# RG-LRU stage of a four-layer decoder trunk: another order of the products, the norms and the gate, and the prompt's state stored in rows

## The edit

- The gate product and its gelu of step k move from step k-1's place into step k's; the x product is still two steps ahead. The order on TensorE within a step is x(k+2), two output products, gate(k+1), r(k+1), two output products, i(k+1); the output products of a tile are made in twos, over the first two steps of the next tile.
- The gated outputs no longer overwrite the normed input: groups 1 to 3 have a buffer `y` of their own. The gate buffer is single instead of double.
- The norms are made a tile ahead: that of tile 1 before the loop, that of tile t+2 with its squares in step 2 of tile t and the rest in step 3.
- The prompt's last three convolution inputs lie as three more columns behind the samples' rows, its last state as one more column behind the samples' states. They are transposed with them and leave as rows of the same buffers; the four transfers of single elements are gone. VectorE adds the residual in twos.

```diff
     r_Wx = lay("WxBD", [128, 8, 128], BF16)
-    r_halo = lay("halo", [128, 8, 3], F32)
-    r_hcar = lay("hcar", [128, 8], F32)
-    r_halo_s = lay("halo_s", [128, 8, NSEQ * 3], F32)
+    r_rows = lay("rows", [128, 8, NSEQ * 3 + 3], F32)
+    r_halo = r_rows[:, :, NSEQ * 3:NSEQ * 3 + 3]
+    r_halo_s = r_rows[:, :, 0:NSEQ * 3].rearrange("p c (b j) -> p c b j", j=3)
     r_h0s = lay("h0s", [128, 8, NSEQ], F32)
-    r_convs_o = lay("convs_o", [128, 8, NSEQ * 3], F32)
-    r_hs_o = lay("hs_o", [128, 8, NSEQ], F32)
+    r_hs_o = lay("hs_o", [128, 8, NSEQ + 1], F32)
+    r_hcar = r_hs_o[:, :, NSEQ]
     r_xn = [lay("xnTb%d" % i, [128, 8, 512], BF16) for i in range(2)]
     r_y0 = lay("y0", [128, 2, 2, 512], BF16)
-    r_gate = lay("gate", [128, 2, 2, 512], F32)
+    r_y = lay("y", [128, 6, 512], BF16)
+    r_gate = lay("gate", [128, 2, 512], F32)
     r_xc = lay("xc", [128, 2, 2, 512], F32)
...
         begin(sp, "mix1")
-        sp.wait_ge(a_full, rg_a("norm", 1))
+        sp.wait_ge(a_full, rg_a("x", 1))
         sp.dma_start(out=r_stin[0][:48, :], in_=I["st_conv"][:, :]).then_inc(s_rst, 16)
         sp.dma_start(out=r_stin[1][:16, :], in_=I["st_h"][:, :]).then_inc(s_rst, 16)
-        sp.wait_ge(s_hx, 1)
-        with nc.allow_non_contiguous_dma(reason="small state out"):
-            for k in range(3):
-                sp.dma_start(out=O["conv_p"][k].rearrange("(c p) -> p c", p=128), in_=r_halo[:, :, k]).then_inc(s_rdma, 16)
-            sp.dma_start(out=O["h_p"].rearrange("(c p) -> p c", p=128), in_=r_hcar[:]).then_inc(s_rdma, 16)
         sp.wait_ge(ry_free, rg_out(3, 7) + 2)
         sp.dma_start(out=O["conv_s"], in_=r_stin[0][:48, :]).then_inc(s_rdma, 16)
+        sp.dma_start(out=O["conv_p"], in_=r_stin[0][48:51, :]).then_inc(s_rdma, 16)
         sp.wait_ge(ry_free, rg_out(3, 7) + 4)
         sp.dma_start(out=O["h_s"], in_=r_stin[1][:16, :]).then_inc(s_rdma, 16)
-        sp.wait_ge(s_rdma, 96)
+        sp.dma_start(out=O["h_p"].unsqueeze(0), in_=r_stin[1][16:17, :]).then_inc(s_rdma, 16)
+        sp.wait_ge(s_rdma, 64)
         sp.sem_inc(s_stage, 1)
...
             Wg, Wx = w_ready(wb0), w_ready(wb0 + 1)
-            def p1(k):
+            def p1(k, Wi, what):
                 t = k // 4
                 w, xn = TILES[t][1], r_xn[t % 2]
-                if k % 4 == 0:
+                if k % 4 == 0 and what == "x":
                     pe.wait_ge(s_xn, M0[st] + t + 1)
-                for Wi, what in ((Wx, "x"), (Wg, "gate")):
-                    if k < RG:
-                        for s in range(2):
-                            c = 2 * (k % 4) + s
-                            bk = A.fill()
-                            acc(ps[:, bk, :], [(Wi[:, kc, c * 128:(c + 1) * 128], xn[:, kc, :]) for kc in range(8)], a_full)
-                    else:
+                if k < RG:
+                    for s in range(2):
+                        c = 2 * (k % 4) + s
                         bk = A.fill()
-                        for c in range(8):
-                            for kc in range(8):
-                                ins = pe.matmul(ps[:, bk, 64 * c:64 * c + 64], lhsT=Wi[:, kc, c * 128:(c + 1) * 128],
-                                                rhs=xn[:, kc, :w], start=(kc == 0), stop=(kc == 7))
-                        ins.then_inc(a_full, 1)
-                    assert A.k == rg_a(what, k)
+                        acc(ps[:, bk, :], [(Wi[:, kc, c * 128:(c + 1) * 128], xn[:, kc, :]) for kc in range(8)], a_full)
+                else:
+                    bk = A.fill()
+                    for c in range(8):
+                        for kc in range(8):
+                            ins = pe.matmul(ps[:, bk, 64 * c:64 * c + 64], lhsT=Wi[:, kc, c * 128:(c + 1) * 128],
+                                            rhs=xn[:, kc, :w], start=(kc == 0), stop=(kc == 7))
+                    ins.then_inc(a_full, 1)
+                assert A.k == rg_a(what, k)
             def p2(k, wt):
...
                     acc(ps[:, bk, :w], [(Wo[:, fc, oc * 128:(oc + 1) * 128],
-                                         r_y0[:, t % 2, fc, :w] if fc < 2 and t < 4 else r_xn[t % 2][:, fc, :w])
+                                         r_y0[:, t % 2, fc, :w] if fc < 2 else r_y[:, fc - 2, :w])
                                         for fc in range(8)], ry_full)
...
             norm(M0[st], 512)
-            p1(0)
-            p1(1)
+            p1(0, Wx, "x")
+            norm(M0[st] + 1, 512)
+            p1(1, Wx, "x")
             r_part(0)
+            p1(0, Wg, "gate")
             i_part(0)
...
                 t, q = divmod(k, 4)
-                if q == 1:
-                    norm(M0[st] + t + 1, TILES[t + 1][1])
+                if q == 3 and t < 3:
+                    norm(M0[st] + t + 2, TILES[t + 2][1])
                 if k + 2 <= RG:
-                    p1(k + 2)
+                    p1(k + 2, Wx, "x")
+                if t > 0 and q < 2:
+                    out(t - 1, 4 * q, 4 * q + 2)
+                p1(k + 1, Wg, "gate")
                 r_part(k + 1)
-                if t > 0 and q == 0:
-                    out(t - 1, 0, 2)
-                if t > 0 and q == 1:
-                    out(t - 1, 5, 7)
-                i_part(k + 1)
-                if t > 0 and q == 0:
-                    out(t - 1, 2, 5)
-                if t > 0 and q == 1:
-                    out(t - 1, 7, 8)
-                if k == 3:
+                if t > 0 and q < 2:
+                    out(t - 1, 4 * q + 2, 4 * q + 4)
+                if k == 2:
                     pe.wait_ge(s_rst, 32)
...
                             (lambda c: r_stin[1][:16, c * 128:(c + 1) * 128], 16, 128)])
+                i_part(k + 1)
             out(3, 0, 8)
             pe.wait_ge(s_co, 1)
-            turned([(lambda c: r_convs_o[:, c, :], 128, 48)])
+            turned([(lambda c: r_rows[:, c, :], 128, 51)])
             pe.wait_ge(s_ho, 1)
-            turned([(lambda c: r_hs_o[:, c, :], 128, 16)])
+            turned([(lambda c: r_hs_o[:, c, :], 128, 17)])
             out(4, 0, 8)
...
             def gate(k):
+                if k >= 1:
+                    act.wait_ge(s_yb, k)
                 for s in range(2 if k < RG else 1):
                     bk = A.take(act)
-                    act.activation(out=r_gate[:, k % 2, s, :], in_=ps[:, bk, :], func=AF.Gelu).then_inc(a_free, 1)
+                    act.activation(out=r_gate[:, s, :], in_=ps[:, bk, :], func=AF.Gelu).then_inc(a_free, 1)
             def tanhs(k):
...
             norm_rt(M0[st], 512)
-            table(GELU)
+            norm_sq(*TILES[1])
             xext(0)
             tap(0)
-            gate(0)
+            norm_rt(M0[st] + 1, 512)
             for k in range(RG + 1):
...
                     tap(k + 1)
-                    gate(k + 1)
-                if k < RG and q == 1:
-                    norm_rt(M0[st] + t + 1, TILES[t + 1][1])
+                gate(k)
+                if q == 3 and t < 3:
+                    norm_rt(M0[st] + t + 2, TILES[t + 2][1])
                 table(LNEXP)
                 exps(k)
-                if k < RG and q == 0:
-                    if k == 4:
+                if q == 2 and t < 3:
+                    if k == 2:
                         act.wait_ge(ry_full, 4)
-                    norm_sq(*TILES[t + 1])
+                    norm_sq(*TILES[t + 2])
             act.drain().then_inc(s_stage, 1)
...
             dve.memset(r_Wx[:], 0.0).then_inc(s_rz, 1)
-            own(dve.memset(r_halo[:], 0.0))
-            own(dve.memset(r_hcar[:], 0.0))
+            own(dve.memset(r_halo, 0.0))
+            own(dve.memset(r_hcar, 0.0))
             Y = Ring(4, ry_full, ry_free, 2)
             TT, STT = dve.tensor_tensor, dve.scalar_tensor_tensor
-            def norm_t(t):
+            def norm_part(t, first, last):
                 t0, w = TILES[t]
-                if t >= 2:
-                    dve.wait_ge(ry_full, rg_out(t - 2, 7))
-                norm(M0[st] + t, t0, w, gmix[:, 1, :], r_xn[t % 2][:, :, :w])
+                m = M0[st] + t
+                if first == 0:
+                    dve.wait_ge(s_rs, m + 1)
+                    if t >= 2:
+                        dve.wait_ge(a_full, rg_a("gate", 4 * t - 5))
+                for c in range(first, last):
+                    ins = STT(r_xn[t % 2][:, c, :w], x[:, c, t0:t0 + w], gmix[:, 1, c:c + 1], rs[m % 2][:, :w],
+                              ALU.mult, ALU.mult)
+                if last == 8:
+                    ins.then_inc(s_xn, 1)
             def sums(t, first, last):
...
                     dve.wait_ge(s_xcb, k)
-                    own(dve.tensor_copy(xe[:, :, 0:3], r_halo_s[:].rearrange("p c (b j) -> p (c b) j", j=3)))
+                    xe4 = xe.rearrange("p (c b) j -> p c b j", c=8)
+                    own(dve.tensor_copy(xe4[:, :, :, 0:3], r_halo_s))
                     own.wait()
                     dve.wait_ge(a_free, rg_a("x", k))
```

(60 more changed lines are left out.)

## The computation

```python
def rglru_block(h, conv_buf, h0, w_in, conv_w, conv_b, w_a, b_a, w_x, b_x, lam, w_out):
    gate, xb = jnp.split(h @ w_in, 2, axis=-1)
    gate = jax.nn.gelu(gate)
    x_ext = jnp.concatenate([conv_buf.astype(xb.dtype), xb], axis=1)
    xc = conv_b + sum(x_ext[:, k:k + T] * conv_w[k] for k in range(CONV_W))
    new_buf = x_ext[:, T:]
    xh = xc.reshape(bsz, T, HEADS_B, HD_B)
    r = jax.nn.sigmoid(jnp.einsum('bthi,hij->bthj', xh, w_a).reshape(bsz, T, D_RNN) + b_a)
    i = jax.nn.sigmoid(jnp.einsum('bthi,hij->bthj', xh, w_x).reshape(bsz, T, D_RNN) + b_x)
    log_a = -LRU_C * r * jax.nn.softplus(-lam)
    a = jnp.exp(log_a)
    mult = jnp.sqrt(jnp.maximum(-jnp.expm1(2.0 * log_a), 0.0))
    bx = mult * (i * xc)
    bx = bx.at[:, 0].add(a[:, 0] * h0)
    _, hs = lax.associative_scan(comb, (a, bx), axis=1)
    y = (hs * gate) @ w_out
    return y, new_buf, hs[:, -1]
```

## Baseline

| | |
|---|---|
| time, median of 3 runs | 3385.27 us (3381.91 to 3388.82) |
| profiled execution, its own time | 3395.98 us |
| its span on the slowest core (core 6) | 3394.9 us |
| spans of the eight cores | 3364.5 to 3394.9 us |
| PE, DVE, ACT busy over the span | 85%, 45%, 40% |
| the RG-LRU stage on core 6, first work to the next stage's first work | 846.6 to 1206.2 us |
| granted TensorE clock in 875 to 1125 us, by stretches of 25 us | 0.70 to 1.00 |

### Profiler output for the unedited kernel

One profiled execution on the slowest core, in us unless ns is written; L12 is line 12 of the kernel. 1 busy time (PEld: TensorE's weight loads), 2 busy tenths in 40 slices (PEclk: granted clock), 3 DMA queues, 4 the chain that ended last, 5 costly groups with the idle time before them and its releaser, 6 DMA issues.

```text
span 3394.9 us, 47069 instructions; the slowest of 8 cores (3364.5 to 3394.9 us)
## 1 busy us (share of the span) xinstructions
PE 2884.7 (85%) x17120; PEld 1391.1 (41%) x17120; DVE 1532.5 (45%) x2853; ACT 1353.5 (40%) x2219; POOL 88.9 (3%) x143
## 2 busy tenths in 40 slices
PE   0797989999677669999986578899998988999993
PEld 0443444444233324444443434344444443444442
DVE  0454456732577624765146955322123553212224
ACT  0542543332688643433442111533433534343323
POOL 0000000000000000000000000000000000000000
PEclk9898999999798889999988789999998998999996
DMA  8201322331200531242112391221123004112002
GB/s 136 85 1 29 53 51 65 77 78 25 32 1 1 50 31 25 71 96 53 26 32 110 116 50 16 41 50 26 26 50 69 1 4 75 26 25 51 1 1 103
DMA packets 108432, 157.65 MB, mean 46 GB/s; under 512 B 49760, under 2 KB 51952, under 8 KB 105072
## 3 DMA queue, kind: packets, MB, share of 16 engines
q0 software_dynamic: 48576, 92.54, 17.4%
q1 hardware_dynamic: 59632, 62.09, 7.7%
HBM read 218.25 MB, written 28.88 MB: 73 GB/s over the span
## 4 chain that ended last, share of the span: by engine, by line
PE 70%; DVE 15%; ACT 5%; issue 4%; SPq 3%; DMA 2%; DVEq 0%; ACTq 0%; another core or an unknown queue 0%
PE ps L629 69%; SPq L215 2%; ACT sq L1052 1%; DVE p_tab L1418 1%; DVE xn_all L1397 1%; SPq L545 1%; DMA xin<-xp 1%; PE ps L633 1%; DVE xnTb L1397 1%; DVE xc L1847 1%; DVE c_wre L1956 1%; DVE c_wim L1956 1%; DVE p_tt L1418 1%; DMA y_p<-yo 1%; DMA h_s<-stin 1%
## 5 line engine op out<-in xcount | busy, mean ns | idle before, releaser
L629 PE MATMUL ps<-xn_all,W 128*128 128x512 bf16 (+1 forms) x5120 | 945.6, 344 | 36.6 <-DVE xn_all L1397 33.7
L629 PE MATMUL ps<-hb,W 128*128 128x512 bf16 (+1 forms) x5120 | 936.3, 343 | 31.4 <-DVE x L1405 30.7
L1405 DVE TENSOR_TENSOR x<-ps,x 128x512 f32<-128x512 f32 (+1 forms) x720 | 424.7, 597 | 1050.7 <-PE ps L629 1048.2
L1102 ACT ACTIVATE rl<-ps 128x512 f32<-128x512 f32 (+1 forms) x640 | 332.1, 519 | 1034.1 <-PE ps L629 1032.4
L629 PEld LDWEIGHTS ps<-xn_all,W 128*128 128x128 bf16 x5120 | 436.4, 98 | 531.1 <-issue 55.3
L629 PEld LDWEIGHTS ps<-hb,W 128*128 128x128 bf16 x5120 | 433.3, 98 | 521.9 <-issue 44.6
L1107 ACT ACTIVATE hb<-rl 128x512 bf16<-128x512 f32 (+1 forms) x640 | 355.1, 555 | 60.3 <-ACT rl L1102 1.9
L629 PE MATMUL ps<-xnT,W 128*128 128x512 bf16 (+1 forms) x1280 | 237.0, 349 | 25.7 <-DVE xnT L1710 22.4
L629 PE MATMUL ps<-xnTb,W 128*128 128x512 bf16 (+1 forms) x768 | 181.5, 394 | 39.7 <-DVE xnTb L1397 26.7
L1397 DVE SCALAR_TENSOR_TENSOR xn_all<-x,gffn,rs 128x512 bf16<-128x512 f32 (+1 forms) x160 | 92.9, 653 | 214.2 <-ACT rs L1064 214.2
L629 PE MATMUL ps<-sq,onesb 128*128 128x512 bf16 (+1 forms) x360 | 95.8, 421 | 104.4 <-ACT sq L1052 102.8
(11 more groups left out here) (245 smaller groups left out, 2083.5 us busy)
## 6 DMA issues: line engine op xcount, KB each, us to landing
W<-w_ff POOLq DMA_DIRECT2D x64, 1024.0 KB, 13.9
c_wt<-w_scr SPq DMA_DIRECT2D x8, 1280.0 KB, 7.4
W<-w_in_a POOLq DMA_DIRECT2D x8, 1024.0 KB, 14.4
xin<-xp SPq DMA_DIRECT2D x16, 512.0 KB, 8.9
t_scr<-p_tab SPq DMA_DIRECT2D x8, 1024.0 KB, 4.6
c_tab<-t_scr SPq DMA_DIRECT2D x8, 1024.0 KB, 9.4
y_p<-yo SPq DMA_DIRECT2D x16, 512.0 KB, 2.7
W<-w_out_a POOLq DMA_DIRECT2D x4, 1024.0 KB, 25.1
```

Of the source, the lines that this page charges most:

```text
L629: ins = pe.matmul(out, lhsT=l_, rhs=r_, start=(i == 0), stop=(i == n - 1))
L1102: act.activation(out=rl[:, :w], in_=ps[:, bk, :w], func=AF.Relu).then_inc(a_free, 1)
L1405: dve.tensor_tensor(x[:, oc, t0:t0 + w], ps[:, bk, :w], x[:, oc, t0:t0 + w], ALU.add).then_inc(d_free, 1)
```

## On the chip

About level: a run takes 0.27% less time than it did.

Over eleven executions of each kernel the medians are 3381.03 us after the change and 3387.03 us before. Left out of the comparison are executions in which the chip lowered the clock of one die's cores; the ratio of the others is 0.9973, with a 95% interval of 0.9961 to 0.9984: 9 us faster. That is a third of the 27 us that were forecast, and the median lies above the range of 3336 to 3375 us.

The account below looks back on a forecast made before the run. Stages follow one another, so the stage's saving reaches the kernel's end; ScalarE bounds a plain loop step. 17 us (wait at stage end) plus some 10 us (loop) made 27 us, or 3358 us; expected about 3357, range 3336 to 3375 us.

Parts of the forecast that it names:

- The step of the forecast that failed first: End of the RG-LRU stage: sending the prompt's states as rows removes the wait for SyncE's queue, 17 us.
- The step that failed second: RG-LRU loop: norm made ahead brings a tile to 69 us, 3 less; some 10 us for four tiles.
- the squares' 3.6 us: Step 2 of a tile in the loop: expected to take 14.4 us plus 3.6 us for the norm's squares.
- The rival of the forecast: Six output-product steps: TensorE at lower clock, 28.5 us each instead of 21.6, about 3410 us; chance of slower 0.05.

Follow-up runs that it names:

- the rows alone: Kernel before, with only the prompt's state stored as further columns and sent as rows, four single-element transfers gone; ratio 0.9964 (0.9915 to 1.0012).

## Afterwards

### Why the prediction was wrong: the right two places, both taken for more than they gave

The change did make the kernel faster, by 9 us of 3386 (ratio 0.9973), where 27 us had been forecast: 17 us for a wait at the end of the RG-LRU stage and 10 us for a shorter loop. Both gains were there; both sizes were wrong.

**The main cause of the gain is the store of the prompt's state, and it is worth 6 to 7 us and not 17.** Four transfers of 1024 single elements each left the prompt's convolution inputs and state at the end of the stage; the change sends them as rows with the samples'. The pages of the profile count 49,760 packets under 512 bytes before and 45,604 after, 4,156 fewer, which is about one for each of the 4,096 elements. The Trainium skill says as much ("DMA: Bandwidth & Descriptors", Rules for kernel authors): a strided last dimension becomes one descriptor per element. The trace agrees, by those counts. With this half of the change alone, the slower core of each pair (cores 0 and 1, 2 and 3, and so on) ended at 3375.8 us in the median and not at 3382.1, the faster one at 3367.1 and not 3368.5. Among executions of one occasion in which all eight cores were granted at least 0.935 of the full clock, six with it took 3377 to 3379 us and five of the kernel before 3384 to 3391.

**The step of the forecast that failed first** was to take 17 us from the profile's slowest core, where the next stage started 17.8 us after the last sum, as the saving of the kernel. In the same execution four cores lost 0.4 to 2 us there (their stages took 341 to 343 us, those of the others 356 to 362), and that execution, at 3396 us, was itself 10 us above its kernel's median. In the profiled execution the two cores of a pair ended 22 to 27 us apart. Over 102 pairs with both cores at 0.935 of the full clock or more it was 11.9 us in the median, and over 15 us in 40 of them; without the element transfers it was 9.1 us, and over 15 us in none of 40 pairs. So the wait is large in some pairs and executions only, and most of the usual distance is not owed to it. Whether later stages took back a part of what was saved is not shown.

**The step that failed second** was the loop, taken for 10 us shorter. A step is the work on two of a tile's eight feature blocks, counted from one scan input of VectorE to the next; the prompt has 16 in four tiles. From the first scan input to the last it took 257.9 us instead of 263.6, and the first came 0.7 us later. The last three tiles gave what was expected of them, 9 us together: 71.5, 65.9 and 63.8 us instead of 72.6, 72.0 and 65.5. But the three steps before them were expected to gain and took 56.7 us instead of 53.4. The norm's squares had moved into the last of these, and the transposes of the samples' states too: ScalarE stood idle for 7.3 us ahead of the squares, until the transposes were made, and TensorE for 6.8 us ahead of the i product. The forecast had counted only the squares' 3.6 us there. With the transposes one step earlier and behind the i product, the 27.5 us of this step became 20.9, all 15 steps took 250.7 us, 12.9 less than before the change, and the stage took 329 to 331 us instead of 335 to 338. So the meeting of the two cost 7 us at one place, and without it the loop would have gained what the forecast gave it.

**What did not happen.** The rival of the forecast had TensorE come to the output products at the lower of its two clocks. They took 3.62 us for 16, or 0.226 us each, at a granted clock of 1.00, against 0.45 us for the products of the first norm of the stage, made right after a pause at a granted clock of 0.50. In two of the tiles the x products just ahead of them, made after 2.1 us of idle time, did run at 0.41 to 0.43 us each, but the clock had risen before the output products.

**The two halves are not a sum.** The new order with the element transfers put back was slower than the kernel before (ratio 1.0056, 1.0016 to 1.0095), although its steps were as short as with the whole change: ScalarE's idle time at the end of the stage grew to 23 to 55 us, from 11 to 32. So beside the element transfers, with the weight load where it is, the shorter loop gained nothing. What it adds once they are gone is less sure for the kernel than for the stage: the stage took 335 to 338 us with the whole change and 341 to 342 with the rows alone, and the slower core of a pair ended at 3370.3 us and not 3375.8, but these two were timed on different occasions.

**What stays open.** Why the element transfers are slow on one core of a pair and less so on the other was not settled. With the load of the next weights held until they had landed, their issue fell to 1.65 us for three on every core, but they still took 24 to 39 us after the last issue to release what waited for them. The load is therefore not their only cost. How much it adds depends on the order: in the old one, holding it changed the stage from 341 to 362 us to 343 to 352; in the new one, from 349 to 380 us (where the clock stayed) to 341 to 348. With the load held, ScalarE's idle time was alike in both orders, 12 to 23 and 15 to 22 us. So the longer wait of the new order needs the load, which starts 12 us ahead of the element transfers there and 20 us ahead of them in the old one; that this distance is the reason is likely, but no run changed it alone. In the profile before, and in both runs with the load held, the core of each pair that issued its transfers later, counted from its own start, waited longer for them. That fits two cores that slow each other, but no run had one core of a pair store and the other not.

### What to carry to other kernels

Before a wait at the end of a stage is counted as a saving, look at the same wait on every core and in more than one execution; here the slowest core of the profile showed the wait near its worst, and the metric moved only by what the slowest cores lose in the usual execution. Where a norm or a load is moved to an earlier step, list what else that step already waits for: two moves that are each free can meet in one step, as the squares and the transposes of the states did here. Where other rows are stored anyway, small state is better sent as further rows of the same buffers than element by element.

### What was not expected of the hardware

Four transfers of 4 KB in single elements, issued in 2.2 us, took 24 to 39 us to land while the core's own weight load was held. With the load in flight, in the profile before, SyncE was held for 22 to 27 us on one core of each pair, and for 7.5 to 7.9 us on the other, while it issued three of them. In the new order, which issues the same transfers some 5 us earlier in the stage and 12 instead of 20 us behind the load, ScalarE's idle time at the end of the stage was longer (23 to 55 us, where it had been 11 to 32).
